# Decay rows from running sums and key norms from a diagonal, in a hybrid decoder trunk on one core

### Which function is being tuned?

```
qkv = silu(causal_conv(qkv, conv_w))
q = l2norm(q) * dk ** -0.5                    # x * rsqrt(sum(x * x) + EPS)
k = l2norm(k)
beta = sigmoid(b)
g = -exp(a_log) * softplus(a + dt_bias)       # log decay of each token and head
gc = cumsum(g)                                # within a chunk
decay = where(causal, exp(gc_i - gc_j), 0)
a_mat = where(strict, (k beta) k^T * decay, 0)
sol = solve(eye + a_mat, [v beta, k beta exp(gc)])
attn = q k^T * decay
# over the chunks: v_new = u - w state; o = q exp(gc) state + attn v_new;
#                  state = state exp(gc_last) + (k exp(gc_last - gc))^T v_new
```

### What does the change do?

The log decays are no longer formed by products for each matrix. The gate values of both chunks are spread over 128 columns (`g_wide`), and two products with `upto` (`g_rows`) give rows of running sums. VectorE subtracts the token's own running sum (a column, `unit_cols`), and limits the sign: three tiles `dec_t` and two `dec_s` (`decay_logs`, five operations that read PSUM). ScalarE then takes two exponentials in SBUF (`decays`), which wait for VectorE. The squares of k and their column sums on TensorE are gone: VectorE multiplies the diagonal blocks of k's Gram product with the identity and sums (`accum_out`), so `g_gram_k` moves ahead of `project(7)`, and has to wait for `s5_turn(1)`, which reads the same bank. The sums for q stay.

```diff
                 def spread_gates(v):
                     for a in range(2):
-                        A_(g_later[:, a, :], after, ACT.Copy, scale=gate_g[:, a, ds(v, 1)])
-                    A_(g_bc, ones[:, :], ACT.Copy, scale=gate_g[:, 1, ds(v, 1)])
+                        A_(g_wide[:, a, :], ones[:, :], ACT.Copy, scale=gate_g[:, a, ds(v, 1)])
                     act.drain().then_inc(spread_ready, 1)
...
-                    def decays_t():
-                        act.wait_ge(gb_w, gb0 + 1)
-                        A_(dec_t[:, 0:3:2, :], GB[:, 0:2 * P].rearrange("p (a n) -> p a n", a=2), ACT.Exp).then_inc(dec_raised, 1)
-                        A_(dec_t[:, 1, :], GB[:, 2 * P:3 * P], ACT.Exp, bias=unit_cols[:, u, C_SUF0:C_SUF0 + 1]).then_inc(gb_r, 1)
-
-                    def decays_s():
-                        act.wait_ge(gb_w, gb0 + 2)
-                        A_(dec_s[:, :, :], GB[:, 0:2 * P].rearrange("p (a n) -> p a n", a=2), ACT.Exp).then_inc(gb_r, 1)
+                    def decays():
+
+                        act.wait_ge(dec_logs, n1)
+                        A_(dec_t[:, :, :], dec_t[:, :, :], ACT.Exp).then_inc(dec_raised, 1)
+                        A_(dec_s[:, :, :], dec_s[:, :, :], ACT.Exp, scale=-1.0).then_inc(dec_s_ready, 1)
...
-                        silu_conv(0, gk2)
+                        silu_conv(0)
...
+                    def decay_logs():
+
+                        dve.wait_ge(gb_w, gb0 + 1)
+                        for a in range(2):
+                            row, at = GB[:, a * P:(a + 1) * P], unit_cols[:, u, C_GC0 + a:C_GC0 + a + 1]
+                            TS(dec_t[:, 2 * a, :], row, at, 0.0, ALU.subtract, ALU.min)
+                            TS(dec_s[:, a, :], row, at, 0.0, ALU.subtract, ALU.max)
+                        TS(dec_t[:, 1, :], GB[:, P:2 * P], unit_cols[:, u, C_SUF0:C_SUF0 + 1], None, ALU.add).then_inc(
+                            gb_r, 1)
+                        dve.drain().then_inc(dec_logs, 1)
...
-                    dve.wait_ge(gb_w, gb0 + 3)
-                    TS(gnorm[:, :], GB[:, 0:4], EPS, None, ALU.add).then_inc(gb_r, 1)
+                    dve.wait_ge(ga_w, ga0 + 1)
+                    for a in range(2):
+                        STT(vt[:, :], GA[:, a * P:(a + 1) * P], 1.0, ident, ALU.mult, ALU.mult,
+                            accum_out=gnorm[:, a:a + 1])
+                        dve.drain()
+                    TS(gnorm[:, 0:2], gnorm[:, 0:2], EPS, None, ALU.add)
+                    dve.wait_ge(gb_w, gb0 + 2)
+                    TS(gnorm[:, 2:4], GB[:, 0:2], EPS, None, ALU.add).then_inc(gb_r, 1)
                     dve.drain().then_inc(gsum_ready, 1)
...
+                    def g_rows():
+
                         pe.wait_ge(spread_ready, n1)
                         pe.wait_ge(gb_r, gb0 + 1)
                         for a in range(2):
-                            MM(GB[:, a * P:(a + 1) * P], g_later[:, a, :], upto)
-                        MM(GB[:, 2 * P:3 * P], g_bc, upto).then_inc(gb_w, 1)
-
-                    def g_decay_s():
-                        pe.wait_ge(gb_r, gb0 + 2)
-                        for a in range(2):
-                            last = MM(GB[:, a * P:(a + 1) * P], upto, g_later[:, a, :])
-                        last.then_inc(gb_w, 1)
+                            last = MM(GB[:, a * P:(a + 1) * P], g_wide[:, a, :], upto)
+                        last.then_inc(gb_w, 1)
...
                     def g_gram_k():
+                        pe.wait_ge(conv_done, cv0 + 1)
                         gdn_bank(0)
                         if n:
-                            pe.wait_ge(sa_r, sa0 + 3)
+                            pe.wait_ge(sa_r, sa0 + 4)
```

More of the change, by code:

```diff
@@ L117 @@
 NCOL = 7
-GA_N, GB_N, HA_N, RA_N, SA_N = 20, 4, 11, 3, 4
+GA_N, GB_N, HA_N, RA_N, SA_N = 20, 3, 11, 3, 4
 INPUTS = ['x', 'positions', 'norm_w', 'w_in', 'gdn_conv_w', 'gdn_a_log', 'gdn_dt_bias', 'gdn_norm_w',
@@ L255, in trunk_kernel @@
         gate_s = mix[:, :, :].rearrange("p (a b) n -> p a (b n)", a=2)
-        g_later = in_work(2, P)
-        g_bc = sq[:, 2, :]
+        g_wide = in_work(2, P)
         dec_t = in_work(3, P)
@@ L850, in _ @@
                         ahead(5)
-                        act.wait_ge(gdn_qkv_used, n1)
-                        decays_t()
+                        decays()
                         if n == 0:
@@ L865, in _ @@
                         ahead(1)
-                        act.wait_ge(gdn_qkv_used, n1)
-                        decays_t()
                         ahead(2)
-                        decays_s()
+                        decays()
                         stage_conv(B_GK, 0)
@@ L925, in _ @@
                     act.drain().then_inc(ha_r, 1)
-                    act.wait_ge(gb_w, gb0 + 4)
+                    act.wait_ge(gb_w, gb0 + 3)
                     for a in range(2):
@@ L1492, in _ @@
                             s5_add(1)
+                        decay_logs()
                         bounds()
@@ L1531, in _ @@
                     dve.wait_ge(ga_w, ga0 + 1)
-                    dve.wait_ge(gb_r, gb0 + 3)
+                    dve.wait_ge(dec_s_ready, n1)
                     for a in range(2):
@@ L1935, in g_norms @@
                         pe.wait_ge(conv_done, cv0 + 2)
-                        pe.wait_ge(gb_r, gb0 + 3)
-                        for m, t in enumerate((gk2, gq2)):
-                            for a in range(2):
-                                last = MM(GB[:, 2 * m + a:2 * m + a + 1], t[:, a * P:(a + 1) * P], ones[:, 0:1])
+                        pe.wait_ge(gb_r, gb0 + 2)
+                        for a in range(2):
+                            last = MM(GB[:, a:a + 1], gq2[:, a * P:(a + 1) * P], ones[:, 0:1])
                         last.then_inc(gb_w, 1)
                     def g_gram_k():
+                        pe.wait_ge(conv_done, cv0 + 1)
                         gdn_bank(0)
                         if n:
-                            pe.wait_ge(sa_r, sa0 + 3)
+                            pe.wait_ge(sa_r, sa0 + 4)
                         for a in range(2):
@@ L1951, in g_values @@
                         pe.wait_ge(conv_done, cv0 + 3)
[L1952 removed]
+                        pe.wait_ge(gb_r, gb0 + 3)
                         for a in range(2):
@@ L2121, in _ @@
                         project(5)
-                        g_decay_t()
+                        g_rows()
                         if l == 0:
@@ L2125, in _ @@
                         project(6)
-                        g_decay_s()
+                        g_gram_k()
                         if l == 0:
@@ L2144, in _ @@
                         project(6)
+                        g_gram_k()
                         project(7)
                     g_norms()
-                    g_gram_k()
                     project(8)
```

6 lines of the change are left out of this document (1 added, 5 removed).

### What did one profiled run look like?

How to read it: one execution, slowest core, us unless ns; L and a number is a source line. 1 busy time by engine, 2 the same in 40 slices (tenths; PEclk the granted TensorE clock), 3 DMA queues, 4 the chain that set the end, 5 groups by cost and what they waited for, 6 DMA issues and landing times.

```text
span 2916.0 us, 46745 instructions
## 1 busy us (share of the span) xinstructions
PE 2869.0 (98%) x17852; PEld 2562.9 (88%) x17852; DVE 1977.4 (68%) x3177; ACT 1574.0 (54%) x2401; POOL 422.3 (14%) x637
## 2 busy tenths in 40 slices
PE   7999999999999999999999999999999999999998
PEld 6899999999998888888889999999999888888887
DVE  6887788778875555555567877788778755555554
ACT  6556665666564444444556556655665644444443
POOL 3223132213200000000011332123211000000000
PEclk9999999999999999999999999999999999999999
DMA  6676677677766666666656766676667666666655
GB/s 163 163 172 166 175 181 174 164 177 179 175 175 195 194 194 195 193 192 185 192 129 165 178 171 174 172 179 171 171 171 181 181 195 195 192 192 195 194 180 166
DMA packets 636367, 521.56 MB, mean 179 GB/s; under 512 B 26480, under 2 KB 504496, under 8 KB 635760
## 3 DMA queue, kind: packets, MB, share of 16 engines
q1 hardware_dynamic: 612944, 483.46, 59.1%
q0 software_dynamic: 22816, 34.00, 6.8%
q10 hardware_dynamic: 384, 1.11, 0.1%
HBM read 487.02 MB, written 2.10 MB: 168 GB/s over the span
## 4 chain that ended last, share of the span: by engine, by line
PE 65%; issue 26%; DVE 4%; ACT 2%; DVEq 1%; POOL 1%; DMA 1%; ACTq 0%; POOLq 0%
PE PJ L1794 42%; PE S L1794 16%; PE RA L1794 3%; PE GB L1794 2%; DVE mix L1367 1%; DVE w_lo L1223 1%; POOL gnorm L585 0%; POOL w_lo L500 0%; DVE region L1402 0%; ACT w_lo L649 0%; DVE region L1404 0%; DVE region L1405 0%; DVEq L1406 0%; DVE region L1412 0%; DVEq L1413 0%
## 5 line engine op out<-in xcount | busy, mean ns | idle before, releaser
L1223 DVE TENSOR_TENSOR w_lo<-raw_w,w_hi 128x1024 fp32r<-128x1024 f32 (+1 forms) x912 | 1055.3, 1160 | 757.3 <-ACT w_hi L651 729.9
L651 ACT ACTIVATE w_hi<-raw_w 128x1024 fp32r<-128x1024 f32 x912 | 962.5, 1058 | 791.4 <-PE PJ L1794 342.5
L1794 PE MATMUL PJ<-h_hi,w_hi 128*128 128x256 f32 x2560 | 744.7, 291 | 1.6 <-DMA w_lo<-raw_w 1.6
L1794 PE MATMUL PJ<-h_hi,w_lo 128*128 128x256 f32 x2560 | 724.5, 283 | 0.0
L1794 PE MATMUL PJ<-h_lo,w_hi 128*128 128x256 f32 x2560 | 724.3, 283 | 0.0
L1794 PEld LDWEIGHTS PJ<-h_hi,w_hi 128*128 128x128 f32 x2560 | 490.4, 192 | 9.7 <-issue 6.8
L1794 PEld LDWEIGHTS PJ<-h_lo,w_hi 128*128 128x128 f32 x2560 | 490.6, 192 | 0.0
L1794 PEld LDWEIGHTS PJ<-h_hi,w_lo 128*128 128x128 f32 x2560 | 489.9, 191 | 0.0
L1794 PE MATMUL PJ<-w_hi,h_hi 128*128 128x512 f32 x1152 | 461.5, 401 | 1.9 <-DVE h_lo L1698 1.9
L1794 PE MATMUL PJ<-w_hi,h_lo 128*128 128x512 f32 x1152 | 450.4, 391 | 0.0
L1794 PE MATMUL PJ<-w_lo,h_hi 128*128 128x512 f32 x1152 | 449.9, 391 | 0.0
(11 more groups left out here) (386 smaller groups left out, 3988.6 us busy)
## 6 DMA issues: line engine op xcount, KB each, us to landing
raw_w<-w_in SPq DMA_DIRECT2D x576, 512.0 KB, 3.9
raw_w<-w_in SPq DMA_DIRECT2D x512, 128.0 KB, 2.7
raw_w<-w_branch SPq DMA_DIRECT2D x128, 512.0 KB, 4.2
raw_w<-w_out SPq DMA_DIRECT2D x64, 512.0 KB, 4.1
w_lo<-raw_w POOLq DMA_DIRECT2D x112, 256.0 KB, 4.3
raw_w<-s_glu_w SPq DMA_DIRECT2D x16, 512.0 KB, 4.5
ret_decay<-c_ret POOLq DMA_DIRECT2D x16, 128.0 KB, 3.8
out<-x_tok SPq DMA_DIRECT2D x4, 512.0 KB, 4.0
```

What stands on the lines that cost most here:

```text
L651: A_(w_hi[i % RING][:, :, :], raw_w[i % RING][:, :, :], ACT.Copy).then_inc(hi_ready, 1)
L1223: TT(w_lo[i % RING][:, 0:ks, :], raw_w[i % RING][:, 0:ks, :], w_hi[i % RING][:, 0:ks, :].bitcast(f32), ALU.subtract).then_inc(raw_used[i % ...
L1794: return nc.tensor.matmul(o, w, m, start=start, stop=stop)
```

### How fast was the old version?

| | |
|---|---|
| median of 3 runs | 2917.91 us (2917.57 to 2918.38) |
| profiled execution | 2917.88 us, span of its instructions 2916.0 us |
| TensorE busy | 2869.0 us, 98% |
| VectorE busy | 1977.4 us, 68% |
| ScalarE busy | 1574.0 us, 54% |
| POOL busy | 422.3 us, 14% |
| granted TensorE clock, mean | 0.998 |

### What was predicted before the run?

The prediction took TensorE, busy 98% of the span, as the bound, with VectorE just behind it at r_turn and g_gram_q. Its terms, 21.0 + 0.5 + 1.9 + 2.0 = +25.4 on 2917.9, gave 2943 us, range 2932 to 2954.

### Faster or slower?

New time over old: 1.0091, so slower.

| kernel | median us (lowest to highest) | ratio to before, 95% interval |
|---|---|---|
| before | 2917.94 (2917.57 to 2918.38) | |
| after | 2944.67 (2943.28 to 2945.62) | 1.0091 (1.0074 to 1.0109) |

The change makes the kernel 0.9% slower. The profiled execution after took 2943.28 us for a span of 2941.5, mean granted clock 0.995. The medians differ by 26.7 us, the spans of the two profiled executions by 25.5; the rows of before and after in this document come from these two executions.

What follows compares the result with a forecast made beforehand.

Steps and rivals of the forecast that it cites:

- TensorE saves 1.04 a unit, spent in front of two waits: TensorE products: 1.04 us less a unit, 16.6 in 16 units, spent waiting at r_turn and g_gram_q.
- First place, +1.15 by POOL's order: At r_turn: POOL's root, queued behind the mask, delays the normalization, so r_turn moves +1.15 us; TensorE stalls about 2.0.
- Rival (b): POOL's order does not bind: +0.6 at r_turn, about +0.95 at g_gram_q, 2936 us; chance 0.14.
- POOL's mask on VectorE's S5 products: nothing, at most 0.5: POOL's mask now falls on VectorE's S5 products: taken as no cost, up to 0.5 us a unit for the range.
- Middle: 0.49 from the square, 0.25 to spare at g_gram_k: ScalarE without k's square saves 0.49 us; second S5 turn ends +0.66 late; g_gram_k has 0.25 to spare.
- Sums 0.84, g_gram_q +1.50: At gnorm: VectorE's two key norm sums and a small operation cost 0.84 us, so g_gram_q comes +1.50 us.
- 14 units, +21.0: The 14 units with u > 0: the g_gram_q delay of +1.50 us in each, +21.0 us in all.
- First unit of layer 0, +0.5: Layer 0, u = 0: gnorm hangs on ScalarE's phases, less 0.36 there, 0.84 more on VectorE: +0.5 us.
- Layer 1's first unit, +1.9, and clock, +2.0: Layer 1, u = 0: logs behind s5_add(1) delay g_gram_q +1.9 us; TensorE stands 6 us; half clock adds 2.0.
- (c): Clock falls in ordinary units too, behind the 2.0 us stall: 0.6 us a unit, at most +9, 2952; chance 0.15.
- (d): ScalarE's table load starts only when VectorE's logs are there, the root with it: +0.4 us a unit, 2949; chance 0.10.
- (f): ScalarE's table load costs about 1380 ns of drain more, root 1.38 us later, about 2962 us; chance 0.02.

Runs made afterwards that it cites:

- e11: Changed kernel with logs and exponentials early, first units rearranged, s5_add(0) behind ahead(3), s5_add(1) ahead of s5_scan(1), two scans behind h_scores(2): 2905.41 us, ratio 0.9956.
- e12: Kernel before with three moves of VectorE's S5 steps: s5_add(0) and s5_add(1) later, second tile's two scans behind h_scores(2): 2914.40 us, ratio 0.9986.
- e1: Changed kernel with POOL taking the root of the retention's variance ahead of the mask: 2942.06 us, ratio 1.0082.
- e3: Kernel before with the norm part alone (k's norms from its Gram diagonal, no square of k), decays as before: 2925.27 us, ratio 1.0023.
- e10: Kernel before with s5_add(0) moved behind ahead(3) and s5_add(1) moved to just ahead of s5_scan(1): 2930.59 us, ratio 1.0040.
- e9: Changed kernel with early logs, rearranged first units, s5_add(0) behind ahead(3), SiLU's table early, and s5_add(1) moved ahead of s5_scan(1): 2925.17 us, ratio 1.0021.

### Why was the prediction right, and where not?

The time: 2943.0 predicted, 2944.67 measured, inside the range. By its steps:

- **TensorE saves 1.04 a unit, spent in front of two waits.** It saved 15.9 us of busy time (16.6 predicted). The list of waits shows where it went. e11 shows that it is real, but only half of it comes out there: against e12 the mean distance is 0.50 shorter, and `r_turn` alone still waits 0.43 in each unit.
- **First place, +1.15 by POOL's order.** The chain was right in every link, the size was +0.98. The failed term: 0.13 us between POOL's mask and root, taken from the earlier trace rows. Before, the root had to wait for the variance, which VectorE ended at 154.47; after, it was ready long before, and the root starts 0.70 behind the mask's start (161.04 - 160.34) instead of 0.88. e1 shows how the +0.98 splits: 0.26 POOL, 0.72 VectorE. Rival (b) put the remainder without POOL at +0.6; e1 found 0.72.
- **The five logs: 1.5 us.** They stand 0.26 to 0.27 apart; to the first S5 product it is 158.94 - 157.35 = 1.6.
- **POOL's mask on VectorE's S5 products: nothing, at most 0.5.** Nothing: 0.68 each while the mask runs, as without it. The choice of nothing was right. The reason given, the different operands, fits these products, but is not the whole (last section).
- **Middle: 0.49 from the square, 0.25 to spare at g_gram_k.** The second S5 turn ends 0.50 later, where 0.66 less the 0.17 that the first place was short makes 0.49. `g_gram_k` doesn't wait.
- **Sums 0.84, g_gram_q +1.50.** The sums cost what was said. `g_gram_q` came +1.34 later in ordinary units, again less by the 0.17 from above. e3 alone: +0.34 = 0.84 - 0.49.
- **14 units, +21.0.** Measured 20.0, from the start of a layer's second unit to `g_gram_q` of its last: 10.3 in layer 0, 9.7 in layer 1. The period's 1.34 alone would make 18.8. The rest is mostly small delays of VectorE that differ from unit to unit: four of 0.3 in after, one in before (last section).
- **First unit of layer 0, +0.5: wrong.** It became 2.8 us longer. `g_gram_q` came only 0.6 later there, but TensorE, which arrived earlier, stood 4.0 us in front of it where it had stood 2.40, and worked at half clock from 69.89 to 76.72. Before, there was no half clock at this place. On the other hand the 3.4 us of it that before had from 93.61 are missing in after. The step looked at VectorE's delay alone and put nothing for TensorE arriving earlier, which gave the longer stall; that the half clock behind it is the price is read from these stretches, and no run tests it alone.
- **Layer 1's first unit, +1.9, and clock, +2.0.** q norms +2.9 within the unit (+2.8 predicted), the unit 4.7 longer (3.9). The half clock lasted 10.2 us and not 3.4. From the q norms to `g_gram_q`, 1533.70 - 1527.56 = 6.1 us passed, where the prediction put 3.6 (1516.2 to 1519.8) and 2.0 for the clock besides.
- **Nothing in the wide part.** It got 1.6 us shorter in layer 0. Before had a stretch of half clock there, in the busy times by stretch

```profile
1469.18:1472.59 3.41, 3.41 (x18) 3.41 (x17) 1.61 (x4) 1.68 (x4) 0.00 (x0) 0.50 0.56 144
```

  and after has none. The prediction had no term for that. It is not the change's doing as far as the runs show: of the 14 profiled executions 11 have such a stretch near the end of that part, and after, e3 and e10 have none.

Put together: -0.2 up to the first unit, 2.8 there, 20.0, 4.7, -1.6, -0.2 at the end, 25.5. The prediction had 25.4. That they agree so well is partly luck: the two units with u = 0 were put 2.3 and 0.8 too low, the ordinary units 1.0 too high, and 1.6 came back where nothing was expected. The clock adds to the luck: its +2.0 rested on the half clock that followed a wait of 2.14 us in before, and the same wait of 2.14 in after was not followed by it (last section).

Of the rivals, (c) did not happen: no ordinary unit shows a granted clock of 0.50, with stalls of 1.8. (d) and (f) are out by the rows of ScalarE above. The Trainium skill ("ScalarE: Activation LUTs", What ACT_TABLE_LOAD costs) adds about 1380 ns of drain to each switch; in this trace the exponential starts 0.01 us after a load of 1.28, so here the measurement decides against it.

### What carries over to other kernels?

Work taken from the busiest engine is won only if every engine that it meets is early at the next meeting. Before such a change, list the meetings with under a microsecond to spare on the other side, and sum what the change adds to each of those chains; here the sum was three small VectorE terms and one place in POOL's queue. When the loss has such a cause, the cure is the order: the same operations, moved into idle stretches, went from 0.9% slower to 0.4% faster than before (the moves of the S5 steps alone, on the kernel before, give 0.14%), but each move has to be checked against the next engine that is just in time (e9, e10).

### What was not expected of the hardware?

- **Half clock after short waits is no steady rule.** TensorE waited 1.85 us for a DMA (it started at 55.32) and its clock then was 0.50 from 56.24 to 59.65; before, the wait was 1.57 and the clock stayed at 1.0. The length of the wait doesn't explain it: in e1 the same wait was 1.84, and the clock stayed at 1.0. HGRN's scores in layer 0's first unit waited 2.14 us before and 2.14 after (third row below); before, 3.4 us of half clock followed, after, the clock was 1.00 from 93 to 102. And 14 waits of 1.6 to 1.7 and a few of 1.4 in the ordinary units of after had no such effect. What tells them apart stays open.

```profile
55.32 0.39 PE L1805 MATMUL PJ<-h_hi,w_hi 128*128 128x256 f32 x1 [1.85 <-DMA w_lo<-raw_w]
```

```profile
56.24:59.65 3.41, 3.41 (x17) 3.10 (x17) 2.19 (x11) 1.31 (x3) 0.96 (x2) 0.50 0.88 210
```

```profile
95.43 0.49 PE L1805 MATMUL S<-hkq,work 128*128 128x128 f32 x2 [2.14 <-DVEq L1450]
```

- **VectorE's operations are slowed by some operations of POOL, and not all alike.** S5 adds (both operands in SBUF): 0.60 apart alone, 0.70 beside POOL's multiplications, 1.22 long once beside the mask. S5 products (one operand in PSUM): 0.68 long with or without the mask. But two SBUF operands are not needed: the variance operation of two columns, which reads one SBUF tile and nothing from PSUM, took 0.47 beside the mask, and so in all 14 ordinary units of before (0.45 to 0.47); in after, where the mask comes later, it took 0.17 in each (row below). The Trainium skill ("SBUF — State Buffer", SBUF: two separate sides) says that GpSimd takes turns at a shared pair of ports with an operation of VectorE that runs in a two-port mode, or that has two SBUF inputs while GpSimd's own reads SBUF. For the adds and the products the trace agrees in who meets whom; whether the variance operation runs in a two-port mode no row shows.

```profile
157.06 0.17 DVE L1321 TENSOR_SCALAR r_rs<-r_mv 128x2 f32<-128x2 f32 x1
```

- **VectorE stands still for 0.3 us more in some units, at places that differ.** In after's second unit POOL's root starts 0.57 behind the start of the last `gnorm` operation (first two rows); in all other units it is 0.28 or 0.29. Three more ordinary units of after lose 0.35 elsewhere between the S5 products and `kx`: at 567.30 (third row), 673.8 and 1923.5. The kernel before has one such delay, at 1804.09 (last row), so it doesn't come with the new operations alone. e1 has all four of after's in the same units, and one more. Nothing in the trace explains them, and no run was made for them.

```profile
176.77 0.15 DVE L1529 TENSOR_SCALAR gnorm<-GB 128x2 f32<-128x2 f32 x1
...
177.34 1.02 POOL L585 TENSOR_TENSOR gnorm<-gnorm,mhalf 128x4 f32<-128x4 f32 x1 [8.73 <-DVEq L1530]
...
567.30 1.60 DVE L1359 SCALAR_TENSOR_TENSOR mix<-conv_in,conv_w,mix 128x256 f32<-128x256 f32 x3 [0.45 <-issue]
```

```profile
1804.09 1.04 DVE L1367 SCALAR_TENSOR_TENSOR mix<-conv_in,conv_w,mix 128x256 f32<-128x256 f32 x2 [0.43 <-issue]
```
